# Linear-attention loop of a hybrid transformer block: each chunk carries the next chunk's gate half block, with new homes for first differences and low parts

### What does this kernel compute?

```python
def gla_lru_mixer(h, w_in, gk_w2, gk_b, gla_g, ...):
    proj = h @ w_in
    q, k, v, g_out, gk_lr, lru_x, lru_gate = jnp.split(proj, ..., axis=-1)
    gk = jax.nn.log_sigmoid((gk_lr @ gk_w2 + gk_b).astype(F32)) / GLA_GATE_NORM
    o = gla_chunked(q, k, v, gk)                       # 4 heads, dk 64, dv 128
    o = rms_norm(o, gla_g) * jax.nn.silu(g_out)        # g_out: the "gate"
    y = rglru(causal_dwconv(lru_x, conv_w, conv_b), ...) * jax.nn.gelu(lru_gate)
    return jnp.concatenate([o, y], axis=-1) @ w_out

def step(S, inp):                                      # one chunk of GLA
    qc, kc, vc, bc = inp                               # bc = cumsum(gk)
    decay = jnp.exp(jnp.where(causal, bc_i - bc_j, -jnp.inf))
    A = jnp.einsum('bhid,bhijd,bhjd->bhij', qc, decay, kc)
    o = A @ vc + (qc * jnp.exp(bc)) @ S
    S = S * jnp.exp(blast) + (kc * jnp.exp(blast - bc)).T @ vc
    return S, o
```

### What does the change do?

TensorE computes the gate half block of chunk 0 before the loop, and in chunk c the half block of chunk c + 1. VectorE and ScalarE handle the gate of chunk c inside chunk c, and ScalarE's work is put in another order, with the decays in two parts. The differences of chunks 0 and 1 are formed by VectorE instead of GpSimd. The low parts of the gate's third and fourth weight block and of the first three blocks of the output projection are formed by GpSimd instead of VectorE; the clearing of three buffers moves to GpSimd too. ScalarE rounds the first two gate blocks ahead of a table load, and the output projection's blocks inside the loop.

```diff
         lam_exp, lru_decay, lru_gain, lru_root, lru_y = (sem("lam_exp"), sem("lru_decay"), sem("lru_gain"),
                                                          sem("lru_root"), sem("lru_y"))
         gk_log, gk_part, gk_cum = sem("gk_log"), sem("gk_part"), sem("gk_cum")
+        gla_zero = sem("gla_zero")
         gprep = Steps(sem("gla_prep"), "a b")
         gpool = Steps(sem("gla_pool"), "a b")
         gexp = Steps(sem("gla_exp"), "a b")
...
                         gprep.done(last, "a")
                 gprep.done(tt(e[:, 7], b[:, :, CH - 1:CH].to_broadcast([P, 2, CH]), b, ALU.subtract), "b")
 
+            def split_lo(n):
+
+                s = plan.slot[n]
+                pool.wait_ge(w_hi, n + 1)
+                nc.gpsimd.tensor_tensor(wlo[s][:], wraw[s][:], whi[s][:].bitcast(F32), ALU.subtract).then_inc(w_split, 1)
+
             def gla_operands(c):
 
                 tt = nc.gpsimd.tensor_tensor
...
             gprep.credit(pool)
             nc.gpsimd.memset(one_col, 1.0).then_inc(cols_set, 1)
             nc.gpsimd.memset(eps_col, EPS).then_inc(cols_set, 1)
-            pool.wait_ge(gk_cum, 2 * NCH)
             pool.wait_ge(lru_y, LRU_T)
-            gla_decays(0)
+            for buf in (*gla["AT"], gla["S"]):
+                nc.gpsimd.memset(buf, 0.0).then_inc(gla_zero, 1)
+            ng, no = plan.at["mix0g"][0], plan.at["out0"][0]
             pool.wait_ge(evac, plan.at["mix0b"][1] + 4)
+            pool.wait_ge(w_split, ng + 2)
             for c in range(NCH):
-                if c + 1 < NCH and c < 1:
-                    gla_decays(c + 1)
                 gla_operands(c)
                 if 1 <= c < NCH - 1:
                     gla_decays(c + 1)
+                if c in (2, 4):
+                    split_lo(ng + 1 + c // 2)
+            for n in range(3):
+                split_lo(no + n)
             with pool.Fori(0, NCH) as p:
                 for g in range(2):
                     gdn(p, g)
...
                     A(R(t), R(t), ACT.Sqrt).then_inc(lru_root, 1)
                 splits(ub + 4)
                 splits(ub + 5)
+                splits(ub + 6)
+                splits(ub + 7)
                 nc.scalar.preload_act_table_set("natural_log_exp_and_others")
                 eng.wait_ge(lru_y, LRU_T)
                 ug = plan.at["mix0g"][1]
 
-                def decays(c):
-                    e, at = gla["E"][c % 2], slice(c * CH, (c + 1) * CH)
+                def decays_a(c):
+                    e = gla["E"][c % 2]
                     eng.wait_ge(gprep.sem, gprep.at("a", c))
                     gexp.done(A(e[:, 0:4], e[:, 0:4], ACT.Exp), "a")
+
+                def decays_b(c):
+                    e, at = gla["E"][c % 2], slice(c * CH, (c + 1) * CH)
                     eng.wait_ge(gsel.sem, gsel.at("q", c - 2))
                     A(e[:, 8], work[:, 16:18, at], ACT.Exp)
                     A(gla["decay"][c % 4], work[:, 16:18, (c + 1) * CH - 1:(c + 1) * CH], ACT.Exp)
...
                     link(A(gla["sig"], gla["sig"], ACT.Ln, bias=one_col))
                     A(gla["sig"], gla["sig"], ACT.Exp, scale=-1.0).then_inc(sig_ready, 1)
 
-                decays(0)
-                splits(ub + 6)
-                decays(1)
-                splits(ub + 7)
-                splits(ub + 8)
+                for c in range(2):
+                    decays_a(c)
+                    decays_b(c)
                 for c in range(NCH + 1):
+                    if 1 <= c < NCH - 1:
+                        decays_a(c + 1)
+                    if c < NCH:
+                        gate(c)
+                    if 1 <= c < NCH - 1:
+                        decays_b(c + 1)
                     if c:
                         output(c - 1)
                     if c < NCH:
                         token_major(c)
-                    if c:
-                        gate(c - 1)
-                        if c < NCH:
-                            splits(ug + c)
-                    if c + 2 < NCH:
-                        decays(c + 2)
-                for n in range(3):
-                    split_hi(plan.at["out0"][0] + n)
+                    if c in (0, 2):
+                        splits(ug + c)
+                    if c >= 5 and c < NCH:
+                        split_hi(plan.at["out0"][0] + c - 5)
 
                 eng.wait_ge(gstate.sem, gstate.at("S", NCH - 1))
                 eng.dma_start(hres[:], xT).then_inc(x_in, 16)
...
                     lru_scan(2 * t)
                     lru_scan(2 * t + 1)
                 eng.wait_ge(lru_y, LRU_T)
-                for buf in (*gla["AT"], gla["S"]):
-                    link(V.memset(buf, 0.0))
+                eng.wait_ge(gk_cum, 2 * NCH)
+
+                def first_decays(c):
+                    e, b = gla["E"][c % 2], work[:, 16:18, c * CH:(c + 1) * CH]
+                    for level in range(LEVELS):
+                        b_lo, b_up = halves(b, level)
+                        e_lo, e_up = halves(e[:, level], level)
+                        ref = b_lo[:, :, :, b_lo.shape[3] - 1:b_lo.shape[3]].to_broadcast(list(b_lo.shape))
+                        TT(e_lo, ref, b_lo, ALU.subtract)
+                        last = TT(e_up, b_up, ref, ALU.subtract)
+                        if level == 3:
+                            gprep.done(last, "a")
+                    gprep.done(TT(e[:, 7], b[:, :, CH - 1:CH].to_broadcast([P, 2, CH]), b, ALU.subtract), "b")
+
+                for c in range(2):
+                    first_decays(c)
+                    splits(ub + 6 + c)
                 for t in (2, 3):
                     evacuate(ub + 4 + t, unit(8 + t))
-                splits(ub + 6)
-                splits(ub + 7)
-                splits(ub + 8)
-                eng.wait_ge(gk_cum, 2 * NCH)
                 eng.wait_ge(evac, ub + 8)
+                eng.wait_ge(gla_zero, 3)
                 n0 = KT
                 ug = plan.at["mix0g"][1]
 
...
 
                 for c in range(NCH + 1):
                     if c < NCH:
+                        gate(c)
                         decayed_queries(c)
                         select(c, 0)
-                    if c:
-                        gate(c - 1)
-                    if c < NCH:
                         select(c, 1)
                     if c:
                         state(c - 1)
-                        if c < NCH:
-                            splits(ug + c)
                     if c < NCH:
                         select(c, 2)
-                    if c:
-                        gated(c - 1)
-                    if c < NCH:
+                        gated(c)
                         select(c, 3)
-                for n in range(3):
-                    split_lo(plan.at["out0"][0] + n)
+                count["split"] = plan.at["out0"][0] + 3
                 for t in range(LRU_T):
                     V.tensor_copy(part(t, 0), unit(t)).then_inc(hi_ready, 1)
                     eng.wait_ge(hi_ready, n0 + t + 1)
...
                     eng.wait_ge(hi_ready, n0 + LRU_T + h + 1)
                     TT(part(LRU_T + h, 1), unit(8 + h), part(LRU_T + h, 0).bitcast(F32), ALU.subtract) \
                         .then_inc(act_ready, 1)
+                eng.wait_ge(w_split, plan.at["out0"][0] + 3)
                 split_lo(plan.at["out0"][0] + 3)
 
             def mixer1():
...
                 for k in range(8):
                     both_halves(nb + k, ub + k)
                 ng, ug = plan.at["mix0g"]
-                eng.wait_ge(evac, ub + 8)
 
                 def pair(c, p):
                     e, at = gla["E"][c % 2], slice(c * CH, (c + 1) * CH)
...
                     if kts[-1] == KT - 1:
                         last.then_inc(unit_done, 1)
 
+                gate(0, range(KT))
+                eng.wait_ge(evac, ub + 8)
                 for c in range(NCH + 1):
+                    more = c + 1 < NCH
                     if c < NCH:
                         pair(c, 0)
                         pair(c, 1)
-                        gate(c, (0, 1))
+                        if more:
+                            gate(c + 1, (0, 1))
                     if c:
                         output(c - 1)
                     if c < NCH:
                         pair(c, 2)
-                        gate(c, (2, 3))
+                        if more:
+                            gate(c + 1, (2, 3))
                         token_major(c)
                         pair(c, 3)
-                        gate(c, (4, 5, 6, 7))
+                        if more:
+                            gate(c + 1, (4, 5, 6, 7))
                 eng.wait_ge(gstate.sem, gstate.at("S", NCH - 1))
                 for h in range(GLA_H):
                     eng.wait_ge(o_sq, h + 1)
```

### Where does the old version spend its time?

How to read it: one execution, slowest core, us unless ns; L and a number is a source line. 1 busy time by engine, 2 the same in 40 slices (tenths; PEclk the granted TensorE clock), 3 DMA queues, 4 the chain that set the end, 5 groups by cost and what they waited for, 6 DMA issues and landing times.

```text
span 3367.8 us, 44998 instructions
## 1 busy us (share of the span) xinstructions
PE 3191.3 (95%) x17766; PEld 2603.1 (77%) x17766; DVE 1610.8 (48%) x2412; ACT 1087.7 (32%) x2050; POOL 164.6 (5%) x294
## 2 busy tenths in 40 slices
PE   7998799989999999998999899989999999999997
PEld 5676698767788888886788678869777788888886
DVE  6275646336433333347655456643733733333335
ACT  3342444224222222234211256634423522222222
POOL 0027200000000000000000011100000000000000
PEclk9998999999999999999999899989999999999998
DMA  3110141101111111111322222113100111111112
GB/s 117 38 44 13 69 138 37 33 19 38 51 50 50 50 50 50 44 44 51 108 93 99 85 60 59 53 32 119 50 25 26 50 51 44 46 48 44 46 47 75
DMA packets 80740, 189.17 MB, mean 56 GB/s; under 512 B 6240, under 2 KB 39280, under 8 KB 80112
## 3 DMA queue, kind: packets, MB, share of 16 engines
q1 hardware_dynamic: 40320, 141.91, 13.3%
q10 hardware_dynamic: 40304, 45.64, 3.9%
HBM read 166.55 MB, written 20.97 MB: 56 GB/s over the span
## 4 chain that ended last, share of the span: by engine, by line
PE 81%; DVE 11%; ACT 4%; issue 2%; DMA 1%; POOL 1%; DVEq 0%; ACTq 0%; SPq 0%
PE ps L2015 54%; PE ps L2031 12%; PE ps L2373 2%; PE ps L2162 2%; PE ps L2142 1%; DVE work L1195 1%; DVE hres L1226 1%; DVE work L1211 1%; PE ps L2497 1%; ACT whi L559 1%; DVE wlo L1179 1%; DMA wraw<-wstream_dram 1%; PE ps L2320 1%; PE ps L2378 1%; PE ps L2480 1%
## 5 line engine op out<-in xcount | busy, mean ns | idle before, releaser
L2015 PE MATMUL ps<-act,whi 128*128 128x512 f32 x3712 | 1182.7, 400 | 33.1 <-DVE wlo L1179 16.9
L2015 PEld LDWEIGHTS ps<-act,whi 128*128 128x128 f32 x3712 | 704.6, 191 | 201.5 <-DVE wlo L1179 19.5
L2015 PE MATMUL ps<-act,wlo 128*128 128x512 f32 x1856 | 734.0, 395 | 0.0
L2015 PE MATMUL ps<-hid,whi 128*128 128x512 f32 x2048 | 637.6, 393 | 3.2 <-DVE work L1467 2.3
L559 ACT ACTIVATE whi<-wraw 128x1024 fp32r<-128x1024 f32 x262 | 276.2, 1058 | 916.9 <-DMA wraw<-wstream_dram 916.0
L1179 DVE TENSOR_TENSOR wlo<-wraw,whi 128x1024 fp32r<-128x1024 f32 x262 | 334.5, 1279 | 469.7 <-ACT whi L559 466.8
L2015 PEld LDWEIGHTS ps<-hid,whi 128*128 128x128 f32 x2048 | 384.3, 188 | 88.7 <-DVE wlo L1179 4.5
L2015 PEld LDWEIGHTS ps<-act,wlo 128*128 128x128 f32 x1856 | 353.6, 191 | 78.5
L2015 PE MATMUL ps<-hid,wlo 128*128 128x512 f32 x1024 | 398.2, 389 | 0.0
L2031 PE MATMUL ps<-act,whi 128*128 128x512 f32 x1408 | 382.3, 394 | 7.4 <-DVE work L1569 4.3
L2031 PEld LDWEIGHTS ps<-act,whi 128*128 128x128 f32 x1408 | 266.7, 190 | 67.3 <-issue 10.2
(11 more groups left out here) (267 smaller groups left out, 3241.7 us busy)
## 6 DMA issues: line engine op xcount, KB each, us to landing
wraw<-wstream_dram SPq DMA_DIRECT2D x262, 512.0 KB, 3.5
qkvz<-work ACTq DMA_DIRECT2D x32, 512.0 KB, 2.6
work<-qkvz ACTq DMA_DIRECT2D x64, 256.0 KB, 3.3
hres<-xT_dram ACTq DMA_DIRECT2D x8, 512.0 KB, 11.7
hres<-xT_dram ACTq DMA_DIRECT2D x1, 4096.0 KB, 12.5
outT_dram<-hres SPq DMA_DIRECT2D x16, 256.0 KB, 2.0
work<-memT_dram ACTq DMA_DIRECT2D x2, 1024.0 KB, 4.8
work<-masks_in_dram ACTq DMA_DIRECT2D x1, 1024.0 KB, 15.7
```

The lines of the kernel that those rows point to most:

```text
L2015: last = mm(out_of(u)[:, 0:width], (wlo if hl else whi)[s][:, at:at + P], rhs(kt, xp, e), start=kt == hl == xp == 0, stop=kt == kts - 1 an ...
```

### How long did it take before?

| | before |
|---|---|
| time, median of 3 (lowest to highest) | 3368.68 us (3365.59 to 3370.04) |
| profiled execution: time, span | 3369.55 us, 3367.8 us |
| mean granted TensorE clock | 0.976 |
| busy, share of the span: PE, PEld, DVE, ACT, POOL | 95%, 77%, 48%, 32%, 5% |
| shares of the chain that ended last: PE, DVE, ACT, POOL | 81%, 11%, 4%, 1% |
| 235 to 385 us: first pair of scores, last gate matmul | 250.16, 383.75 us |
| end of the last matmuls of the loop (L2306) | 388.02 us |

### Did it help?

The kernel needs nearly the same time, 0.41% less.

| | before | after |
|---|---|---|
| median of 20 executions each | 3367.51 us (3353.19 to 3375.97) | 3353.53 us (3339.78 to 3372.15) |
| ratio, 95% interval | | 0.9959 (0.9944 to 0.9975) |
| profiled execution: time, span | 3369.55, 3367.8 us | 3344.12, 3342.3 us |
| start of the last matmul of the weight blocks ahead of the loop | 242.0 us | 237.2 us |
| start of the matmuls over the heads behind it | 393.9 us | 370.8 us |

What follows compares the result with a forecast made beforehand. The prediction took TensorE to set the loop's pace, GpSimd close behind, and summed 12 + 3 + 17 - 3 + 4 = 33 us, all on the path, to 3336 us, 8 times in 10 between 3325 and 3350 us.

Steps and rivals of the forecast that it cites:

- TensorE's wait for the gate's PSUM bank: In each loop chunk: TensorE's 1.8 us wait for bank 7 should go, a chunk falling from 15.36 to about 13.5 us.
- seven chunks and the one with a weight split: In the loop: about 12 us gained over seven chunks, some 3 us more in the chunk holding a VectorE weight split.
- The warning that was misread: At the entry: three splits took 17.62 us on VectorE beside GpSimd's small operations, read as about 6 us each and more.
- GpSimd's five low parts fit in its slack: In and behind the loop: at most 3.2 us each, fitting GpSimd's slack or lying behind its last operands.
- the rival built on them: In the loop: GpSimd becomes the bound, its low parts stretch and block VectorE's selections; 3378 us, chance of slower 0.03.
- The entry, 17 us: Before the loop: first split ahead of GpSimd, first gate half block (about 6.5 us) filling TensorE's hole; 17 us gained.
- a last chunk without a gate: At the loop's end: no gate matmuls left to hide VectorE's selections, 3 us lost.
- The tail, 4 us: After the loop: three roundings leave ScalarE's path to the squares, most of the 5.9 us wait goes; 4 us gained.

### Why was the prediction wrong?

**The main cause.** The change gained 14.0 us by the medians, not the forecast 32.7, because single operations of VectorE with two inputs in SBUF are now held in the loop while GpSimd works on. In the changed kernel's trace the product of the gate with its sigmoid, 0.69 us long when undisturbed, took 14.56 and 7.59 us, and TensorE stood still for 14.4 us behind the selections that follow it. With GpSimd made to wait in each chunk until the product is done, nothing left out, the median was 3337.93 us, 28.8 us below before; with both kinds of two-input operations of the loop left out (this product, and the multiplication of the queries with their decays) it was 3323.12 us, 42.9 us below.

**That TensorE's wait for the gate's PSUM bank would go, about 1.8 of 15.36 us a chunk: right.** An undisturbed chunk takes 13.32 us (first pairs of scores of three chunks at 294.58, 307.90 and 321.22 us), where about 13.5 was forecast.

**That seven chunks and the one with a weight split would give 15 us: this is the step that failed.** It was added up as if each engine's work ran at its old durations once the waits were gone; a hold of VectorE inside the loop was put at nothing, without a reason. (The 12 us for seven chunks in it were also summed loosely: 7 x (15.36 - 13.5) is 13.0.) From the first pair of scores of chunk 1 to that of chunk 7 the kernel before took 95.3 us. After the change it was 99.4 us, so nothing was gained there but 4.1 us lost: the stretches from chunk 1 to 3 and from chunk 5 to 7 took 40.55 and 32.17 us instead of twice 13.32 each, that is 19.4 us for the two holds. With no two-input operation the same stretch takes 6 x 13.32 = 79.9 us, a gain of 15.4 us. So the size would have been right without the holds.

**The warning that was misread.** Three low parts of weights at the loop's entry took 17.62 us on VectorE beside GpSimd in the kernel before, and the prediction read them as about 6 us each. They were one of 14.72 us and two that took 2.98 us together, as VectorE's timeline of the kernel before shows in two short windows (243 to 246 us, 259.5 to 262 us). A hold as long as that of the changed kernel was thus in the trace before; the prediction took it for a general slowing, and only of such low parts.

```profile
243.59 14.72 DVE L1179 TENSOR_TENSOR wlo<-wraw,whi 128x1024 fp32r<-128x1024 f32 x1
```

```profile
258.23 2.98 DVE L1179 TENSOR_TENSOR wlo<-wraw,whi 128x1024 fp32r<-128x1024 f32 x2
```

**That GpSimd's five low parts fit in its slack: right, and the rival built on them was wrong in its cause.** They took 2.3 to 2.4 us each. The rival had them stretch to about 6 us each and block VectorE's selections. With the low parts back on VectorE three products were still held for 11.28 to 13.19 us, and the time, 3357.04 us, was not lower. With the two-input operations gone, GpSimd was busy for 20.00 of 20 us, its low parts included, and TensorE too. The holds do not need the low parts: GpSimd's instructions of 128 columns, 0.4 to 0.5 us each, are enough.

**The entry, 17 us, less 3 us for a last chunk without a gate: together 14 us, measured 19.7.** From the last weight matmul ahead of the loop to the first scores of chunk 1 it went from 31.7 to 16.8 us: the half block of chunk 0 fills the hole, the granted clock stays at 1.00 (2.4 GHz) where it had been 0.50 (1.2 GHz) from 255 to 265 us, and the low parts run before GpSimd starts (1.22 us each instead of 17.62 for three). The last chunk did not cost 3 us but gained 4.8 (19.0 to 14.2 us), as its gate matmuls are no longer in it.

**The tail, 4 us: measured 2.7.** TensorE's wait for the first square fell from 5.9 to 3.2 us.

The terms add up to the trace's stage: 19.7 - 4.1 + 2.7 = 18.3 us, from 151.9 to 133.6.

**Beside the Trainium skill.** The Trainium skill, "SBUF — State Buffer", section "Who interferes with whom", states that a VectorE instruction with two SBUF inputs contends with a GpSimd instruction that reads SBUF, as its second input comes through the shared read interface. The traces agree on who is hit: product, decayed queries and low parts were held, operations with an input in PSUM were not. The Trainium skill says on the same page, in "Summary: rules for kernel authors", that the second one to issue blocks until the first finishes. Here that held when GpSimd stopped after the instruction in question (2.53 us for a product behind a low part of 2.38 us), but a product was held through some thirty GpSimd instructions when they came without a gap; there the measurement decides.

**How long a hold lasts.** Ten of the twelve holds in the loops of the changed kernel and its variants ended within 0.6 us of a point where GpSimd stopped to wait for another engine: the one of 14.56 us where GpSimd then rested for 5.31 us. So most of them lasted until GpSimd had nothing more to do. Two (7.59 and 7.89 us) and that of 14.72 us in the kernel before ended without such a stop.

**What stays open.** Why an operation gets in at once one time and is passed over for 12 us another time. A missing pause is not enough: with GpSimd's pause in the kernel before filled with more multiplications no hold came in the loop, ratio 1.0013 (0.9998 to 1.0028). Nor is it the moment of arrival as far as the traces resolve it: a product that started 0.23 us after the start of the same GpSimd multiplication took 0.78 us in the changed kernel and 13.19 us in the one with the low parts back on VectorE. So it is also not shown which part of the change brings the holds into the loop. Nor was it measured how often the holds occur over many executions; the profiled execution was 9.4 us faster than the median of the changed kernel.

### What carries over to other kernels?

Before work is put closer together, list VectorE's operations with both inputs in SBUF and ask of each how long GpSimd can run on at that time before it has to wait for somebody; where that is long, take a hold of some 10 us into the range (5.4 to 14.6 us were seen in these loops). Look in the trace before for the longest single instruction of such a group and not for its mean. A wait that makes GpSimd pause for such an operation was worth 15.6 us here (3353.53 to 3337.93 us; the intervals of their ratios to before do not overlap), although it adds idle time. Shortening the operation that was held did not help, as 8 columns were held like 512, and with one kind left out the other kind was held.

### What did the runs show of the hardware that was not expected?

- The length of a hold has nothing to do with the size of the operation held: 8 columns took 12.05 us, 512 columns 14.56 us, 256 columns 10.93 us; undisturbed they took 0.17, 0.69 and 0.41 us.
- The hold is one-sided: during that of 14.56 us GpSimd's instructions of 128 columns kept their 0.40 to 0.52 us, and only the one at which VectorE got in was longer (1.01 us in place of 0.46).
- A hold costs more than its length where TensorE's clock falls: in the 20 us around the one of 14.56 us TensorE was busy for 9.32 us and the mean granted clock was 0.67, between its two levels of 0.50 (1.2 GHz) and 1.00 (2.4 GHz), and the first gate matmuls after it ran at 2.86 us for six in place of 1.59.
